# The down product of a decoder layer, its 22 rows cut into chunks of 4, 6, 6 and 6 in place of 6, 6, 6 and 4

## The chip, the core and the metric

The kernel runs on one core of a Trainium2 chip. The metric is the time on the device in microseconds (us), the median of several executions. A core has TensorE (PE, the matrix products), VectorE (DVE), ScalarE (ACT), GpSimd (POOL) and SyncE (SP), which here issues nearly all DMAs. Each works through its own instructions in order, and they wait for each other by semaphores.

## The reference, cut to what matters

One layer of a hybrid decoder over 1024 prompt tokens and 8 sample tokens: an input projection, windowed attention beside an mLSTM memory, a gated merge, and a SwiGLU feed-forward block. The change is in the last product of that block, `ff @ w_down`:

```
D_FF = 2816; D_MODEL = 1024
h = _rmsnorm(x, norm2_g)
ff = jax.nn.silu(jnp.einsum('btd,df->btf', h, w_gate)) * jnp.einsum('btd,df->btf', h, w_up)
return x + jnp.einsum('btf,fd->btd', ff, w_down)
```

## The kernel before, in words

All products take fp32 values as a rounded high part and a rest, and are made of three matmuls (high by high, high by rest, rest by high). Tensors lie channel by channel over the partitions: D_FF is `TILES` = 22 rows of 128 channels, D_MODEL is `KD` = 8 blocks of 128, and each row has 1032 tokens (three segments of 344 columns, `SEG`).

The feed-forward block first makes the 22 rows of h (the product of the silu and the up projection), one after the other, and stores each in two halves to the tensor `h_ff` in HBM. The down product then reads them back. It doesn't have room for all: there are 12 slots on chip (`self.slots`, two of tile `rw`, four of `x_a`, two of `ff_lo`, four of `x_c`), and row e lies in slot e modulo 12. So the work is cut into chunks of rows by `chunks_of()` (L128). PE goes through `self.order`: for each chunk n, the 8 output blocks m. Below, "step n.m" is block m of chunk n. A step is a sum over the rows of the chunk, 9 matmuls a row (3 products by 3 segments), into one of two sets of three PSUM banks, taken in turns (`res`). After it DVE adds the sum onto `acc[:, m, :]` (L3524). `acc` starts out as the residual `x_mid`, which SP loads in 8 DMAs (L3431), and the adds of chunk 0 wait until the block's pair of them has landed. A step may only write its banks when the add of the step before the last is done: PE waits `self.added(pe, i - 2)`.

What comes before a row can be multiplied: its load (`load_h`, L3366; the first 12 rows go out as soon as their slot is free and the row is stored; a later one waits until the last product of the chunk in which row e - 12 stood is done), a rounding on ACT (L3493), and the rest on DVE (`dve_rest`, L3506). DVE makes the rests of chunk 0 ahead of its first add, and that of row m of chunk n + 1 behind the add of step n.m.

The weights are 44 pieces of 128x512, q = 0 to 43, in the order in which PE takes them: for each chunk, first the rows' columns 0 to 511 (steps 0 to 3), then those from 512 (steps 4 to 7). SP loads them into three buffers `raw` (L305), POOL splits each into its two parts (L336, L338), in a ring of 15. A place in the ring is free when the fourth step on it (m = 3 or 7) has passed that row. From the 13th piece on, copies of the caches (512 KB each, L313) are issued between the loads. The loads, the copies and the late rows of h are all on SP's one queue, in the order of `Ffn.sp`.

In the last chunk, after step m PE turns block m - 1 of `acc` (8 transposes, L3409), ACT and DVE copy it out of PSUM and SP stores it.

Of the kernel before, what the change touches and what calls it, by code (L numbers as in the profile page):

```python
# [46 lines left out]
TILES = DFF // P  # L47
# [67 lines left out]
def weight_pieces(t):  # L115

    w_in = t["w_in"]
    cols = [x * AW + g * 512 if g != "m" else (CQM, CKM, CVM, CVM + 512)[x] for g, x in KINDS]
    cols += [CGA, CGA + 512, CGB, CGB + 512, COM, COM + 512]
    out = [[(w_in[k * P:(k + 1) * P, c:c + CW], 0)] for c in cols for k in range(KD)]  # L120
    for name, nk in (("w_att_out", 4), ("w_m_out", KD), ("w_o", KD)):
        out += [[(t[name][k * P:(k + 1) * P, c:c + CW], 0)] for c in (0, CW) for k in range(nk)]
    for tiles in chunks_of():
        out += [[(t["w_down"][e * P:(e + 1) * P, c:c + CW], 0)] for c in (0, CW) for e in tiles]
    return out


def chunks_of():  # L128


    return [range(0, 6), range(6, 12), range(12, 18), range(18, TILES)]


def cache_copies(t, o):
# [231 lines left out]
class NormInput:  # L366
# [173 lines left out]
    def sp(self, n):  # L540

        sp, core = self.core.nc.sync, self.core
        if not self.valid(n):
            return
        rows = self.rows(n)
        for v in self.halves(n):
            sp.wait_ge(self.xtd, v + 1)
            part = slice(4 * (v % 2), 4 * (v % 2) + 4)
            sp.dma_start(core.x_t[part, :, self.cols(n)].rearrange("k p c -> p k c"),
                         self.xt[:, v % 2, :].rearrange("p (k c) -> p k c", k=4)[:, :, 0:rows]).then_inc(self.x_out[v % 2], 16)  # L550
# [11 lines left out]
class Projection:  # L562
# [178 lines left out]
    def store(self, v):  # L741


        core, sp = self.core, self.core.nc.sync
        g, x, n = self.kind(v)
        for dst in self.stores(v):
            self.wait_whole(sp, v)
            sp.dma_start(dst, self.zt[0:NB if n == NT else P, v % self.Z, :]).then_inc(self.zout[v % self.Z], 16)
        if self.turned(v):
            t = self.turned_to[v]  # L750
            sp.wait_ge(self.tre, t + 1)
            sp.dma_start(core.m_tr[x, n] if g == "m" else core.a_tr[g, x, n], self.tt[:, t % 2, :]).then_inc(
                self.tout[t % 2], 16)
# [58 lines left out]
class Attention:  # L812
# [51 lines left out]
    def sp(self, u):  # L864

        core, sp = self.core, self.core.nc.sync
        for g, n in self.loads.get(u, ()):
            N = g * NT + n
            if N >= 2:
                sp.wait_ge(self.qk, 2 * N - 2)  # L870
                sp.wait_ge(self.pv, 2 * N - 4)
            self.proj.wait_turned_out(sp, g, 0, n)
            self.proj.wait_turned_out(sp, g, 1, n)
            self.proj.wait_stored(sp, g, 2, n)
            for dst, src in ((self.q[:, N % 2], core.a_tr[g, 0, n].rearrange("p (j c) -> p j c", j=4)),
                             (self.k[:, N % 3], core.a_tr[g, 1, n].rearrange("p (j c) -> p j c", j=4)),
                             (self.v[:, N % 4, :], core.a_v[g, n])):
                sp.dma_start(dst, src).then_inc(self.t_in[N % 2], 16)
# [1974 lines left out]
class Ffn:  # L2853
# [12 lines left out]
    def __init__(self, core, products, c):  # L2866
# [34 lines left out]
        self.new_out = core.store_sem("y_nout")  # L2901
        self.new = self.rs[0:NB, 0:D]
        self.chunks = chunks_of()
        self.order = [(n, m) for n in range(len(self.chunks)) for m in range(KD)]

# [518 lines left out]
    def sp(self):  # L3424
        sp, core, o = self.core.nc.sync, self.core, self.core.o
        for c in range(TILES):
            self.sp_tile(c)
        for e in range(8, 12):
            self.load_h(e)
        for k in range(KD):  # L3430
            sp.dma_start(self.acc[:, k, :], core.x_mid[k]).then_inc(self.products.x_in[k // 2], 16)  # L3431
        for n in range(len(self.chunks)):
            last = self.piece(n, 4) + len(self.chunks[n])
            core.load_weights(min(last + 12, core.taken))
            if n + 2 < len(self.chunks):
                for e in self.chunks[n + 2]:
                    self.load_h(e)
        core.load_weights(core.taken)
        y = o[0][0].rearrange("(a n p) (k c) -> k a p n c", a=2, p=P, c=P)
        for k in range(KD):  # L3440
            for half, done in enumerate((self.ya, self.yv)):
                sp.wait_ge(done, k + 1)
                sp.dma_start(y[k, half], self.turned(k, half).rearrange("p (n c) -> p n c", c=P)).then_inc(
                    self.out[k % 2], 16)
        sp.wait_ge(self.yn, 1)
        sp.dma_start(o[1].rearrange("b s d -> (b s) d"), self.new).then_inc(self.new_out, 16)
        for i in range(2):
            sp.wait_ge(self.out[i], 16 * KD)
        sp.wait_ge(self.new_out, 16)
        sp.wait_ge(core.cache_out, 16 * len(core.copies))  # L3450
# [210 lines left out]
```

## Time and profile before

| what | us |
|---|---|
| median of 3 runs | 2177.56 |
| lowest and highest of the 3 | 2169.65, 2178.44 |
| the profiled execution's own time | 2172.98 |
| its span | 2171.2 |
| PE busy in the span | 2123.0 |
| the down product, first matmul to last add's start | 1906.68 to 2163.31 |

The profile is of one execution. Times in its rows count from the start of the span. A row of the timeline merges instructions that follow each other on one engine; what stands in brackets is how long the engine was idle before, and what released it. A busy PE isn't PE at its peak, since matmuls overlap: to see how fast it goes one takes the distance between the starts of rows. PEclk is the granted TensorE clock as a share of full speed.

### The profile page before, as it was taken

How to read it: one execution, taken by the hardware profiler on the slowest of the kernel's cores; microseconds unless marked ns; L12 is line 12 of the kernel's file. 1: busy time of each engine (PE TensorE's matmuls, PEld its weight loads, DVE VectorE, ACT ScalarE, POOL GpSimd, SP SyncE). 2: the span in 40 equal slices, each digit the busy share in tenths (PEclk: the TensorE clock that was granted, in tenths of full speed). 3: DMA queues.
4: the chain of work that ended last, by engine and by line, in shares of the span. 5: the costliest groups of instructions: out<-in, count | busy, mean ns of one | idle time of the engine just before them, and what ended most of it. 6: DMA issues, size and time to landing. Idle time of an engine off the chain costs nothing.

```text
span 2171.2 us, 36185 instructions
## 1 busy us (share of the span) xinstructions
PE 2123.0 (98%) x14248; PEld 1982.6 (91%) x14248; DVE 1062.8 (49%) x2112; ACT 631.0 (29%) x1353; POOL 715.6 (33%) x636
## 2 busy tenths in 40 slices
PE   7999999999999999999999999998999999999999
PEld 6788899999877778999999999998999999989998
DVE  5675877775233432233265644496455455442222
ACT  5221465544233222333312001232322222121001
POOL 3432321232211222222062344214544544553310
PEclk9999999999999999999999999999999999999999
DMA  6625534355457834555567642315544554396712
GB/s 202 203 98 175 175 119 145 126 191 175 173 171 269 272 129 146 160 153 156 156 229 228 211 139 77 112 53 178 180 164 163 180 174 155 98 373 235 262 46 79
DMA packets 233735, 365.17 MB, mean 168 GB/s; under 512 B 39222, under 2 KB 134262, under 8 KB 230870
## 3 DMA queue, kind: packets, MB, share of 16 engines
q1 hardware_dynamic: 211534, 317.48, 44.4%
q10 hardware_dynamic: 22032, 45.38, 6.1%
q8 instruction: 113, 1.85, 0.3%
q14 instruction: 56, 0.46, 0.1%
HBM read 276.19 MB, written 174.68 MB: 208 GB/s over the span
## 4 chain that ended last, share of the span: by engine, by line
PE 53%; DVE 5%; issue 2%; DMA 1%; ACT 1%; ACTq 0%; SPq 0%; DVEq 0%
PE ps L2848 21%; PE ps L2194 17%; PE ps L361 4%; PE ps L362 4%; PE ps L363 4%; PE ps L1632 1%; DVE x_a L2544 1%; DMA h_mem<-c_ht 1%; DVE acc L3107 1%; PE ps L1407 0%; DVE x_c L2544 0%; PE ps L1624 0%; PE ps L1615 0%; PE ps L1641 0%; DVE misc L3083 0%
## 5 line engine op out<-in xcount | busy, mean ns | idle before, releaser
L336 POOL CAST whi<-raw 128x512 fp32r<-128x512 f32 x228 | 172.9, 758 | 1048.0 <-PE ps L677 429.4
L338 POOL TENSOR_TENSOR wlo<-raw,whi 128x512 fp32r<-128x512 f32 x231 | 320.7, 1389 | 35.1 <-issue 10.8
L361 PE MATMUL ps<-whi,x_a 128*128 128x512 f32 x416 | 179.2, 431 | 0.0
L362 PE MATMUL ps<-wlo,x_a 128*128 128x512 f32 x416 | 167.2, 402 | 0.0
L363 PE MATMUL ps<-whi,x_a 128*128 128x512 f32 x416 | 167.0, 401 | 0.0
L731 ACT ACTIVATE zt<-ps 128x512 f32<-128x512 f32 x104 | 62.1, 598 | 358.4 <-PE ps L363 307.8
L361 PE MATMUL ps<-whi,x_b 128*128 128x512 f32 x416 | 166.0, 399 | 0.0
L363 PE MATMUL ps<-whi,x_b 128*128 128x512 f32 x416 | 166.0, 399 | 0.0
L362 PE MATMUL ps<-wlo,x_b 128*128 128x512 f32 x416 | 165.9, 399 | 0.0
L2848 PE MATMUL ps<-x_a,whi 128*128 128x258 f32 x960 | 154.9, 283 | 1.8 <-DVE acc L2652 1.8
L2848 PE MATMUL ps<-x_c,whi 128*128 128x258 f32 x960 | 154.7, 283 | 1.5 <-POOL wlo L3041 1.5
L2194 PE MATMUL ps<-x_a,whi 128*128 128x344 f32 x792 | 148.4, 323 | 0.8 <-DVE at L1915 0.8
L3041 POOL TENSOR_TENSOR wlo<-wlo_f,whi 128x512 fp32r<-128x512 f32 x88 | 121.3, 1398 | 75.5 <-issue 71.6
L2848 PEld LDWEIGHTS ps<-x_a,whi 128*128 128x128 f32 x960 | 132.4, 190 | 2.1 <-DVE acc L2652 2.0
L2848 PEld LDWEIGHTS ps<-x_c,whi 128*128 128x128 f32 x960 | 132.2, 189 | 1.8 <-POOL wlo L3041 1.7
L2194 PEld LDWEIGHTS ps<-x_a,whi 128*128 128x128 f32 x792 | 129.6, 190 | 1.9 <-issue 1.9
L3524 DVE TENSOR_TENSOR acc<-acc,ps 128x1032 f32<-128x1032 f32 x32 | 39.3, 1229 | 183.6 <-PE ps L2194 176.2
L977 DVE CUSTOM_DVE_ANT_0 sc<-ps,misc 128x128 f32<-128x128 f32 (+1 forms) x192 | 56.0, 348 | 120.6 <-PE ps L928 92.7
L363 PEld LDWEIGHTS ps<-whi,x_a 128*128 128x128 f32 x416 | 104.4, 251 | 10.6
L363 PEld LDWEIGHTS ps<-whi,x_b 128*128 128x128 f32 x416 | 103.5, 249 | 10.3
L362 PEld LDWEIGHTS ps<-wlo,x_b 128*128 128x128 f32 x416 | 103.4, 249 | 10.2
L362 PEld LDWEIGHTS ps<-wlo,x_a 128*128 128x128 f32 x416 | 105.2, 253 | 8.1
(414 smaller groups left out, 4932.4 us busy)
## 6 DMA issues: line engine op xcount, KB each, us to landing
out<-in_cache_kv_w SPq DMA_DIRECT2D x144, 512.0 KB, 6.4
raw<-in_w_in SPq DMA_DIRECT2D x147, 256.0 KB, 4.1
a_tr<-tt SPq DMA_DIRECT2D x48, 256.0 KB, 2.0
out<-in_cache_kv_w SPq DMA_DIRECT2D x24, 508.0 KB, 5.7
raw<-in_w_down SPq DMA_DIRECT2D x44, 256.0 KB, 6.1
gates<-e_sg ACTq DMA_DIRECT2D x16, 516.0 KB, 3.7
rw<-gates ACTq DMA_DIRECT2D x16, 516.0 KB, 4.8
out<-zt SPq DMA_DIRECT2D x26, 256.0 KB
```

The lines of the kernel that those rows point to most:

```text
L336: pool.tensor_copy(self.whi[:, self.place(p), :], raw).then_inc(self.w_hi, 1)
L338: pool.tensor_tensor(self.wlo[:, self.place(p), :], raw, self.whi[:, self.place(p), :].bitcast(F32), ALU.subtract).then_inc(self.w_lo, 1)
L361: nc.tensor.matmul(out, lhs[0], rhs[0], start=start, stop=False)
L362: nc.tensor.matmul(out, lhs[0], rhs[1], start=False, stop=False)
L363: return nc.tensor.matmul(out, lhs[1], rhs[0], start=False, stop=stop)
L731: act.activation(self.zt[:, u % Z, :], ps[:, u % 2, :], ACT.Copy, scale=self.scale(u)).then_inc(self.ev, 1)
L977: ins = dve.tensor_tensor_reduce(self.sc[:, W % 2, 2 * par + j, 0:span], ps[:, 3 + par, 2 * j * P:2 * j * P + span], mask, SCALE, 3 * NEG, ...
L1632: last = pe.matmul(ps[:, bank, at], self.ww[:, self.at(h), :], self.v[:, b, h, :], start=True, stop=True)
L2194: last = nc.tensor.matmul(ps[0:m, bank + s, 0:SEG], w, x[:, s * SEG:(s + 1) * SEG], start=(k == 0 and i == 0), stop=(k == nk - 1 and i == 2))
L2848: last = core.nc.tensor.matmul(core.ps[:, bank + s, 0:Q], a, b[:, s * Q:(s + 1) * Q], start=start and i == 0, stop=stop and i == 2, skip_g ...
L3041: pool.tensor_tensor(core.wlo[:, at, :], self.source(c, x), core.whi[:, at, :].bitcast(F32), ALU.subtract).then_inc(core.a_lo, 1)
L3524: dve.tensor_tensor(seg3(acc[:, m, :]), seg3(acc[:, m, :]), self.res(n, m), ALU.add).then_inc(self.add[0], 1)
```

## The change

`chunks_of()` returns four ranges of other lengths. SP's loop over the chunks loads, behind the weights of chunk n, the rows of chunk n + 2; as chunk 2 now begins with row 10, and rows 10 and 11 are already loaded with the first 12, those two are left out there.

```
 def chunks_of():
-    return [range(0, 6), range(6, 12), range(12, 18), range(18, TILES)]
+    return [range(0, 4), range(4, 10), range(10, 16), range(16, TILES)]
...
             if n + 2 < len(self.chunks):
                 for e in self.chunks[n + 2]:
-                    self.load_h(e)
+                    if e >= len(self.slots):
+                        self.load_h(e)
```

On PE, at step 0.1 (from its second row on) and the start of step 0.2, whose first matmul carries the wait for the first add (the name in brackets is that of a semaphore used again), there stands before:

```order
L2194 MATMUL ps<-rw,whi 128x344 x6
L2194 MATMUL ps<-rw,wlo 128x344 x3
L2194 MATMUL ps<-x_a,whi 128x344 x6
L2194 MATMUL ps<-x_a,wlo 128x344 x3
L2194 MATMUL ps<-x_a,whi 128x344 x6
L2194 MATMUL ps<-x_a,wlo 128x344 x3
L2194 MATMUL ps<-x_a,whi 128x344 x6
L2194 MATMUL ps<-x_a,wlo 128x344 x3
L2194 MATMUL ps<-x_a,whi 128x344 x6
L2194 MATMUL ps<-x_a,wlo 128x344 x3
L2194 MATMUL ps<-rw,whi 128x344 [waits a_hi]
```

and now:

```order
L2194 MATMUL ps<-rw,whi 128x344 x6
L2194 MATMUL ps<-rw,wlo 128x344 x3
L2194 MATMUL ps<-x_a,whi 128x344 x6
L2194 MATMUL ps<-x_a,wlo 128x344 x3
L2194 MATMUL ps<-x_a,whi 128x344 x6
L2194 MATMUL ps<-x_a,wlo 128x344 x3
L2194 MATMUL ps<-rw,whi 128x344 [waits a_hi]
```

Two rows of 9 matmuls fewer stand in each of the two steps ahead of that wait.

On DVE, behind the last work on row 21 of h (L3250), there stands before:

```order
L3250 TENSOR_TENSOR acc<-acc 128x516
L3506 TENSOR_TENSOR rw<-rw 128x1032 x2
L3506 TENSOR_TENSOR x_a<-x_a 128x1032 x4
L3524 TENSOR_TENSOR acc<-acc,ps 128x1032
L3506 TENSOR_TENSOR ff_lo<-ff_lo 128x1032
L3524 TENSOR_TENSOR acc<-acc,ps 128x1032
```

and now:

```order
L3250 TENSOR_TENSOR acc<-acc 128x516
L3507 TENSOR_TENSOR rw<-rw 128x1032 x2
L3507 TENSOR_TENSOR x_a<-x_a 128x1032 x2
L3525 TENSOR_TENSOR acc<-acc,ps 128x1032
L3507 TENSOR_TENSOR x_a<-x_a 128x1032
L3525 TENSOR_TENSOR acc<-acc,ps 128x1032
```

The rests of rows 4 and 5 moved from ahead of the first add to behind the first and the second.

On SP's queue, where the first late rows of h are loaded (`rw` and `x_a` from `h_ff`), there stands before:

```order
L313 DMA out<-in_cache_kv_w 16x8192
L305 DMA raw<-in_w_down 128x512
L313 DMA out<-in_cache_kv_w 16x8192 x2
L3377 DMA rw<-h_ff 128x1032 x2
L3377 DMA x_a<-h_ff 128x1032 x4
L305 DMA raw<-in_w_down 128x512
```

and now:

```order
L305 DMA raw<-in_w_down 128x512
L313 DMA out<-in_cache_kv_w 16x8128
L313 DMA out<-in_cache_kv_w 16x8192
L3377 DMA rw<-h_ff 128x1032 x2
L3377 DMA x_a<-h_ff 128x1032 x2
L305 DMA raw<-in_w_down 128x512
```

They are four rows in place of six, and stand four pieces of weights (and their copies) earlier; the other two rows in `x_a` went to the next group, with those in `ff_lo` and `x_c`.

## Rows read from the trace of the kernel before

**Rows 1.** The page, busy time of PE (and the others) over the span:
```profile
PE 2123.0 (98%) x14248; PEld 1982.6 (91%) x14248; DVE 1062.8 (49%) x2112; ACT 631.0 (29%) x1353; POOL 715.6 (33%) x636
```

**Rows 2.** Chain that ended last, into the down product: start us, us, what:
```profile
1903.71 1.68 DVE acc L3250
1905.39 1.16 DVE rw L3506
1906.54 0.14 issue
```

**Rows 3.** PE's timeline, steps 0.0 and 0.1: start, us, engine, line, operation, tiles:
```profile
1906.68 2.06 PE L2194 MATMUL ps<-rw,whi 128*128 128x344 f32 x6 [5.40 <-DVE rw L3506]
...
1909.39 1.92 PE L2194 MATMUL ps<-rw,whi 128*128 128x344 f32 x6
...
1911.64 1.11 PE L2194 MATMUL ps<-x_a,whi 128*128 128x344 f32 x6
...
1914.47 1.10 PE L2194 MATMUL ps<-x_a,whi 128*128 128x344 f32 x6
```

**Rows 4.** DVE's timeline, the adds of steps 0.0, 0.1 and 0.2:
```profile
1921.51 1.23 DVE L3524 TENSOR_TENSOR acc<-acc,ps 128x1032 f32<-128x1032 f32 x1 [7.35 <-DMA acc<-x_mid]
1922.65 1.23 DVE L3506 TENSOR_TENSOR ff_lo<-ff_lo 128x1032 fp32r<-128x1032 f32 x1
1926.03 1.23 DVE L3524 TENSOR_TENSOR acc<-acc,ps 128x1032 f32<-128x1032 f32 x1 [2.15 <-PE ps L2194]
...
1934.54 1.23 DVE L3524 TENSOR_TENSOR acc<-acc,ps 128x1032 f32<-128x1032 f32 x1 [6.14 <-PE ps L2194]
```

**Rows 5.** SP's timeline, where x_mid is loaded and what stands behind it:
```profile
1910.12 4.77 SPq L3431 DMA_DIRECT2D acc<-x_mid x8
1914.94 2.81 SPq L305 DMA_DIRECT2D raw<-in_w_down x2
```

**Rows 6.** Line L3431, its first three loads of x_mid, issue to landing:
```profile
DMA to landing us min/median/max: 10.0/10.8/11.4
```

**Rows 7.** Line L3431, all eight loads:
```profile
DMA to landing us min/median/max: 10.0/12.9/16.0
```

**Rows 8.** Windows: stretch, its us, busy of each engine, PEclk, DMA share, GB/s:
```profile
1908.50:1909.40 0.90, 0.90 (x5) 0.90 (x5) 0.90 (x2) 0.90 (x2) 0.82 (x2) 0.50 1.08 371
...
1911.60:1913.00 1.40, 1.40 (x11) 1.40 (x10) 1.40 (x2) 0.00 (x0) 1.40 (x1) 1.00 1.02 405
...
1349.10:1351.00 1.90, 1.86 (x15) 1.86 (x16) 0.65 (x1) 1.07 (x1) 1.82 (x3) 1.00 0.64 182
```

**Rows 9.** PE's timeline, a shorter gap earlier in the program:
```profile
1349.14 0.75 PE L2848 MATMUL ps<-x_a,whi 128*128 128x258 f32 x4 [1.81 <-DVE acc L2652]
```

**Rows 10.** POOL's timeline, the splits of q = 10, q = 14 and q = 43:
```profile
1915.95 1.29 POOL L338 TENSOR_TENSOR wlo<-raw,whi 128x512 fp32r<-128x512 f32 x1
...
1938.05 1.29 POOL L338 TENSOR_TENSOR wlo<-raw,whi 128x512 fp32r<-128x512 f32 x1
...
2082.00 1.30 POOL L338 TENSOR_TENSOR wlo<-raw,whi 128x512 fp32r<-128x512 f32 x1
```

**Rows 11.** SP's timeline, the issue of rows 12 and 13 of h:
```profile
1977.62 1.15 SPq L3377 DMA_DIRECT2D rw<-h_ff x2
```

**Rows 12.** Line L3377, those two loads, issue to landing:
```profile
DMA to landing us min/median/max: 8.0/8.9/9.8
```

**Rows 13.** DVE's timeline, the rest of row 12, the adds of steps 1.7 and 2.7:
```profile
1989.17 1.23 DVE L3506 TENSOR_TENSOR rw<-rw 128x1032 fp32r<-128x1032 f32 x1 [2.33 <-ACT rw L3493]
...
2044.83 1.23 DVE L3524 TENSOR_TENSOR acc<-acc,ps 128x1032 f32<-128x1032 f32 x1 [7.23 <-PE ps L2194]
...
2112.93 1.23 DVE L3524 TENSOR_TENSOR acc<-acc,ps 128x1032 f32<-128x1032 f32 x1 [7.28 <-PE ps L2194]
```

**Rows 14.** Chain that ended last, one turning of a block and the last step:
```profile
2156.76 0.87 PE ps L3409 x8
2157.64 5.68 PE ps L2194 x36
```

## The prediction

> **What bounds the kernel now.** I read the page first: PE is busy in 2123.0 us, 98% of the span [rows 1], so the order of work on the other engines matters only where PE has to wait for it. The chain of waits shows where that is. In the down product it has a single entry: DVE's last work on row 21 of h, then the rest of row 0, then 0.14 us, and PE begins at 1906.68 after 5.40 us without work [rows 2, 3]. From there on it is one piece of PE after the other to the end; step 3.7 ends at 1906.68 + 256.63 = 2163.31, with only the seven turnings between steps [rows 14]. Last I read the timelines of DVE, SP and POOL over the first 50 us, asking how much room each wait of PE has now, as two steps of four rows leave less of it than two steps of six.
>
> **What the change doesn't alter.** PE's matmuls are as many as before: 22 rows x 8 blocks x 9 = 1584, each row multiplied with each block once, in either cut. What they cost a row is the same in chunks of six and of four. The adds of steps 1.7 and 2.7 are 2112.93 - 2044.83 = 68.10 us apart for 48 rows [rows 13], 1.419 a row; the last step has four rows in 5.68 us, 1.42 a row [rows 14]. There are still 32 adds, 22 rests and 8 turnings. Entry and end are also as they were: row 0 is made and stored the same way, and behind the last step stand the same add, turning and stores, so the 2171.2 - 2163.31 = 7.9 us of the end stay. A last chunk of six rows spreads the turnings and stores wider (8.51 + 0.87 = 9.4 us apart instead of 6.5), and PE waited for none of them before, so that gains nothing.
>
> **The first two steps: the one cost.** The adds of chunk 0 can't start before the residual has landed. SP issues its eight loads from 1910.12 on; everything ahead of them on the queue is the same after the change, and so is what follows directly [rows 5]. The first three take 10.0 to 11.4 us to land [rows 6], in a stretch in which the DMA engines are full (share 1.02 and 405 GB/s, [rows 8]). DVE stood idle for 7.35 us waiting for them and started the first add at 1921.51 [rows 4]. Before, PE didn't notice: step 0.1's sum was ready when its add began, at 1926.03, so step 0.2, which needs add 0.0, began just before that, some 3 us after 1922.65, when the add was over [rows 4].
>
> After the change, both steps are shorter. Step 0.0 has rows 0 to 3 and ends where its fifth row began before: the rows' starts are 1906.68, 1909.39, 1911.64, then one more row of 1.42, then 1914.47 [rows 3]. Step 0.1 takes 4 x 1.42 = 5.68 us and ends at 1920.15. Step 0.2 has to wait for add 0.0: 1921.51, plus 1.15 until an operation of this length has released PE (1905.39 to 1906.54 in [rows 2]), plus the 0.14 of [rows 2] = 1922.80. PE is idle for 1922.80 - 1920.15 = 2.65 us. That DVE makes two rests fewer ahead of the add (2 x 1.15 and more) doesn't bring it forward, since DVE is idle there anyway and a load ends the wait.
>
> After that the waits go. Step 0.2 runs to 1928.5. Its own add needs the second pair of residual blocks, which was issued within 1.9 us of the first; even the last of the eight lands at 1913.9 + 16.0 = 1929.9 [rows 7], at most 1.4 us after step 0.2 is done, and step 0.3 (5.68 us) covers that. From then on add n.m has a whole step in which to be done, 5.68 us for 1.15 of add and 1.15 of rest (up to 2.3 where POOL works beside DVE).
>
> The 2.65 us aren't given back: PE has no other wait in the rest of the product that could shrink.
>
> **What could be late further on.** With the wait, chunk 0 ends at 1922.80 + 6 x 5.68 = 1956.9, chunk 1 68.1 us later at 2025.0, chunk 2 at 2093.1. Weights: chunk 1 needs q = 8 to 13 from 1956.9 on, and all to q = 14 were split by 1939.3 before [rows 10], with nothing moved ahead of them: 17 us of room. Steps 1.4 on need q = 14 to 19 from 1991; their places are free from the end of step 0.7 at the latest, 34 us before. The last piece must be split before the second turning uses `raw`. It was split at 2083.3 [rows 10]. Now its place is free only in the third row of step 2.7, 2093.1 - 3 x 1.42 = 2088.8, three splits of 1.93 us make it about 2095, and the second turning stands behind step 3.2, at 2118 or later.
>
> Late rows: rows 12 to 15 go out at 1956.9. With the 8.0 to 9.8 us of [rows 12] they are there by 1967, and DVE comes to row 12's rest only behind the add of step 1.2, at 1983.5. Rows 16 to 21 go out at 2025.0, row 16 is there at 2035, rounded by ACT at 2036 and its rest done by 2037.3; DVE wants to make it at 2034.7, so it waits about 2 us, as it did for row 12 before (2.33 us, [rows 11, 13]), and the next add isn't due until 2042.
>
> **The sum.** +2.65 us and nothing else: 2172.98 + 2.65 = 2175.6 us for an execution like the profiled one. The three timed runs lie on both sides of that one, at 2169.65, 2177.56 and 2178.44; with it their mean is 2174.7. I put the new median at 2174.7 + 2.6 = 2177.3 us. That is by the median shown (2177.56) no change at all, and by the mechanism 0.12% slower: neither can be told by a measurement, where I take 0.5%, 11 us, as what it can tell.
>
> **Bounds of the wait.** It hangs on when the first pair of the residual lands. The load that ends the wait is the second, issued at about 1910.7 and 10.8 us on its way. With 8.1 us PE wouldn't wait at all, and a still earlier landing brings nothing more, so 0 is the lower end, though the quickest of the eight took 10.0. With the 16.0 us of the slowest the wait would be 5.2 us longer, 7.9. I take 2.65, as the loads ahead and beside are the same ones.
>
> **Rivals.**
>
> *No wait* (0.15). The first pair lands 2 to 3 us earlier than in this one profile, or step 0.0 starts later for another reason. For it: only one execution is seen. Against it: the eight landing times rise evenly from 10.0 to 16.0, as a full queue gives them. 2174.7 us.
>
> *The wait also costs the clock* (0.15). After the idle 5.40 us ahead of step 0.0, PE ran at a granted clock of 0.50, 1.2 GHz, and was back at 1.00, 2.4 GHz, by 1911.6 [rows 3, 8]. Its first two rows took 2.71 and 2.25 us instead of 1.42: 2.1 us lost. If the new gap does the same, the price is 2.65 + 2.1 = 4.8, and the time 2179.5. Against it: after a gap of 1.81 us earlier, the clock stayed at 1.00 [rows 8, 9]. The new gap lies between these two, nearer to the shorter one. The Trainium skill ("TensorE: Matmul & The Clock Gate", Part 1: The HAM clock gate) says that the point at which the clock changes varies from run to run, with the phase of the monitor; by it some executions would pay and others not. No row here shows that.
>
> *Late rows stall DVE, and DVE PE* (0.04): slower for real. DVE is in order, so a row of h that is late at its rest holds up the adds behind it, and PE two steps on. The place is row 16, in chunk 2: its rest stands ahead of the add of step 2.1, which step 2.3 (from 2050.6) waits for, so it decides from a landing about 21 us after the issue on (2050.6 less 1.15 for the add, 1.15 for the rest, 1.05 for the rounding, less 2025.0, rounded down). To lose 0.5% in all (11 us, 8 beyond the forecast), it would have to take 29 us, against 9.8 seen [rows 12] and 16.0 at the worst [rows 7]. At 29 us: 2174.7 + 2.65 + 8.2 = 2185.6. Rows 12 to 15 have more room yet.
>
> *Faster* (0.03). I find no mechanism of more than the entry's few us; it would be the spread of the runs, some 2167.
>
> The forecast has the remaining 0.63. The spread of the runs before is 8.8 us, 0.4%, larger than all of these, so the range follows from it: from the lowest run less some (2169.65 - 2.6 = 2167) to the highest plus the wait with its clock and as much again (2178.4 + 4.8 + 2.6 = 2186). Within 0.5%: 0.90; slower by more: 0.07 (late rows, and a draw of slow executions on top of the wait); faster by more: 0.03.
>
> **What would show it.** In the changed profile: step 0.0 ends by 1914.5 and 0.1 by 1920.2 from the span's start, or as far behind the first matmul of the product; then PE is idle 2 to 3 us, released by DVE's add, which was released by the DMA of x_mid; PEclk stays at 1.00 there. No other idle time of PE up to the last turning. First matmul to last add's start: 256.6 + 2.7 = 259.3 us. The forecast is wrong if that distance is 256.6 or less, if a second wait of PE appears, above all at steps 1.0, 2.3 or 3.4, or if the stages before the product, whose instructions are the same, change by more than some us.

## The result, and the profile after

The changed kernel is slower by 0.3%: over 20 runs of each the median is 2180.88 us (2175.08 to 2190.37) against 2175.03 (2169.15 to 2180.97), and the ratio is 1.003, with a 95% interval of 1.002 to 1.0039. That is 4.4 to 8.5 us, where the forecast had 2.65. The profiled execution took 2177.67 us, its span 2175.9.

PE has the same matmuls to do, and is busy for 2123.1 us in place of 2123.0. (That the two are so close is chance: in two further profiles of the changed kernel it is 2120.1 and 2125.9.) So the place to look is PE's waits. Its waits in the down product of the changed kernel (engine, line, what it waited for: us in total, times, longest):

```profile
PE ps L2194 <- DVE acc L3525: 5.8, 1, 5.8
PE ps L2194 <- DVE rw L3507: 4.9, 1, 4.9
PE ps L3409 <- DVE misc L3531: 1.1, 1, 1.1
```

The second and third stood in the profile before as well (5.4 and 1.1 us). The first is new, and it is the one that was forecast: PE ahead of step 0.2, waiting for DVE's first add. PE's timeline shows its size and what came behind it, to be read against [rows 3]:

```profile
1903.13 2.06 PE L2194 MATMUL ps<-rw,whi 128*128 128x344 f32 x6 [4.86 <-DVE rw L3507]
...
1911.57 1.11 PE L2194 MATMUL ps<-rw,whi 128*128 128x344 f32 x6
...
1923.22 2.09 PE L2194 MATMUL ps<-rw,whi 128*128 128x344 f32 x6 [5.84 <-DVE acc L3525]
...
1925.97 1.20 PE L2194 MATMUL ps<-rw,whi 128*128 128x344 f32 x6
...
1927.48 1.10 PE L2194 MATMUL ps<-x_a,whi 128*128 128x344 f32 x6
```

The wait is 5.84 us, not 2.65. Behind it the first row takes 2.75 us and the second 1.51 in place of 1.42 each: 1.4 us more, at a granted clock of 0.50, which is 1.2 GHz. The clock fell within the gap, where its mean is 0.68 (windows; PEclk is the third number from the end):

```profile
1914.00:1917.30 3.30, 3.30 (x22) 3.10 (x20) 0.00 (x0) 2.10 (x3) 0.00 (x0) 1.00 1.02 420
1917.30:1923.00 5.70, 0.09 (x1) 0.00 (x0) 1.06 (x1) 3.47 (x4) 0.00 (x0) 0.68 1.03 416
1923.20:1925.00 1.80, 1.78 (x6) 1.78 (x7) 1.80 (x2) 0.00 (x0) 0.00 (x0) 0.50 1.01 406
```

DVE's timeline, to be read against [rows 4], has the add and what ended its idle time, and the last add of the product; SP's, against [rows 5], the queue ahead of it:

```profile
1921.94 1.23 DVE L3525 TENSOR_TENSOR acc<-acc,ps 128x1032 f32<-128x1032 f32 x1 [14.02 <-DMA acc<-x_mid]
...
2168.02 1.23 DVE L3525 TENSOR_TENSOR acc<-acc,ps 128x1032 f32<-128x1032 f32 x1 [7.54 <-PE ps L2194]
```

```profile
1896.73 7.74 SPq L305 DMA_DIRECT2D raw<-in_w_down  x3
1904.52 0.43 SPq L3359 DMA_DIRECT2D h_ff<-misc  x1
...
1910.13 5.18 SPq L3431 DMA_DIRECT2D acc<-x_mid  x8
```

The add starts at nearly the same time as before (1921.94 against 1921.51), and so does the issue of x_mid (1910.13 against 1910.12). But PE entered the product 3.55 us earlier in this execution, at 1903.13. Measured from the first matmul, the residual's add came 18.8 us in, and 14.8 before. The whole product, from the first matmul to the start of the last add, took 2168.02 - 1903.13 = 264.9 us in place of 256.6: 8.3 more, of which 5.84 are the wait, 1.4 the clock behind it, and 0.65 the first four rows (8.44 us against the 7.79 of [rows 3], as the clock came back later); 0.4 are left over. The earlier entry takes 3.55 off that again, which leaves the 4.7 between the spans.

What held x_mid back can be followed in the chain of waits, which no longer runs along PE here. Pieces of it, in order of time:

```profile
1892.52 6.01 DMA raw<-in_w_down
...
1901.98 2.15 POOL wlo L338
1904.15 0.33 SPq L305
...
1910.13 0.44 SPq L3431
1910.57 0.05 issue
1910.62 11.22 DMA acc<-x_mid
```

SP may load weight piece q only when POOL has split q - 3. Three such loads stand in SP's queue ahead of x_mid, so a slow landing of a weight there delays loads that have nothing to do with it. They held the queue for 7.74 us here, and in the profile before for 5.46:

```profile
1899.73 5.46 SPq L305 DMA_DIRECT2D raw<-in_w_down  x3
```

### The profile page after: what moved, and what is told of

Same layout as the page of the kernel before. It is cut to its first block, busy times and chain, and to the rows that moved or that the text cites. A ratio compares the mean times of both kernels' runs of the same rounds, so it can differ in the third digit from the quotient of the medians.

```text
span 2175.9 us, 36185 instructions
## 1 busy us (share of the span) xinstructions
PE 2123.1 (98%) x14248; PEld 1982.7 (91%) x14248; DVE 1064.6 (49%) x2112; ACT 630.9 (29%) x1353; POOL 714.8 (33%) x636
## 4 chain that ended last, share of the span: by engine, by line
PE 51%; DVE 5%; DMA 2%; issue 2%; POOL 1%; ACT 1%; SPq 0%; DVEq 0%; ACTq 0%; POOLq 0%
PE ps L2848 20%; PE ps L2194 16%; PE ps L361 4%; PE ps L362 4%; PE ps L363 4%; PE ps L1632 1%; DMA h_mem<-c_ht 1%; DVE acc L3107 1%; DMA acc<-x_mid 1%; PE ps L1407 0%; DVE x_c L2544 0%; POOL wlo L338 0%; DMA raw<-in_w_down 0%; DVE x_a L2544 0%; PE ps L1624 0%
## 5 line engine op out<-in xcount | busy, mean ns | idle before, releaser
L363 PEld LDWEIGHTS ps<-whi,x_b 128*128 128x128 f32 x416 | 103.5, 249 | 10.3
L361 PEld LDWEIGHTS ps<-whi,x_b 128*128 128x128 f32 x416 | 103.6, 249 | 9.9
```

Of the source, the lines that this page charges most:

```text
L361: nc.tensor.matmul(out, lhs[0], rhs[0], start=start, stop=False)
L363: return nc.tensor.matmul(out, lhs[1], rhs[0], start=False, stop=stop)
```

## The experiments

All ratios are to runs of the kernel before on the same chip, with 95% intervals. "Distance" is that from the first matmul of the product to the start of the last add (256.6 us in the profile before); "add 0.0" is the start of DVE's first add, counted from the first matmul too. The ratios come from many executions, the three columns behind them from one profile each.

| kernel | ratio | wait ahead of 0.2, us | add 0.0 | distance |
|---|---|---|---|---|
| changed, profile above | 1.003 (1.002 to 1.0039) | 5.84 | 18.8 | 264.9 |
| changed, second run | 1.0021 (1.0007 to 1.0035) | 2.16 | 14.6 | 259.4 |
| changed, third (one execution) | | 3.20 | 15.6 | 261.9 |
| before, again (one execution) | | none | 14.4 | 257.1 |
| 6, 4, 6, 6 | 0.9999 (0.9986 to 1.0013) | none | 14.7 | 256.5 |
| changed, x_mid early | 1.0004 (0.9989 to 1.002) | none | 8.2 | 257.0 |
| before, x_mid early | 1.0001 (0.9989 to 1.0014) | none | 11.4 | 257.2 |
| changed, weights behind | 1.0002 (0.9989 to 1.0014) | none | 12.0 | 256.7 |
| before, x_mid late | 1.0031 (1.0019 to 1.0043) | 4.94 | 23.0 | 263.7 |
| 5, 6, 6, 5 | 1.0065 (1.0046 to 1.0084) | none | 15.0 | 271.8 |
| 5, 6, 6, 5, other pairs | 1.0003 (0.9993 to 1.0012) | 0.66 | 15.8 | 257.8 |
| entry reordered, 6, 6, 6, 4 | 0.9986 (0.9975 to 0.9997) | none | 9.5 | 255.3 |
| entry reordered, 4, 6, 6, 6 | 0.9979 (0.9966 to 0.9992) | none | 6.6 | 255.9 |

**Is it the first chunk or the last?** One kernel has the first chunk of before and the last one of after:

```
-    return [range(0, 4), range(4, 10), range(10, 16), range(16, TILES)]
+    return [range(0, 6), range(6, 10), range(10, 16), range(16, TILES)]
```

> Chunks of 6, 4, 6 and 6: the first chunk as before the change, the last one as after it. Theory (the loss is all at the start: steps 0.0 and 0.1 got shorter, the landing of the residual x_mid did not come earlier, and PE waits in front of step 0.2 for the first add and then runs its first rows at 1.2 GHz): the wait is gone or at most 2 us, the distance from the first matmul of the product to the start of the last add is 256 to 259 us, and the time is that of the kernel before, ratio 0.999 to 1.001. Rival (something further on costs: the last chunk of six rows with its turnings, or rows of h that go out later): the distance stays at 262 us or more and the ratio at about 1.003, with no wait in front of step 0.2.

Measured: 0.9999, no wait ahead of step 0.2, a distance of 256.5. Though its second chunk has four rows and the last one six, no loss is measured. The loss belongs to steps 0.0 and 0.1. DVE's first add still waits for x_mid, but PE doesn't wait for it:

```profile
1923.19 1.23 DVE L3525 TENSOR_TENSOR acc<-acc,ps 128x1032 f32<-128x1032 f32 x1 [7.16 <-DMA acc<-x_mid]
```

**Taking the wait away in the changed kernel.**

```
             for e in range(2, 6):
                 self.load_h(e)
+            self.done(sp, TILES - 1, 4)
+            for k in range(2):
+                sp.dma_start(self.acc[:, k, :], core.x_mid[k]).then_inc(self.products.x_in[k // 2], 16)
             core.load_weights(core.last + 8)
...
-        for k in range(KD):
+        for k in range(2, KD):
```

> The changed kernel, with the loads of the first two blocks of x_mid moved forward on SP's queue, behind the load of row 5 of h and ahead of three loads of weights that wait for POOL. Theory: they land before step 0.1 ends, PE doesn't wait ahead of step 0.2, the clock stays at 2.4 GHz there, and the distance from first matmul to last add's start is 256 to 258 us; the ratio to the kernel before is 0.999 to 1.001, so the whole loss of 0.3% goes. Rival (the shorter chunk costs in another way, or the DMA engines are simply full and something else comes late in x_mid's place): a wait of 3 us or more elsewhere, ratio 1.002 to 1.003.

Measured: 1.0004, no wait, distance 257.0. The add now waits for PE, not for a load:

```profile
1917.98 1.23 DVE L3528 TENSOR_TENSOR acc<-acc,ps 128x1032 f32<-128x1032 f32 x1 [4.87 <-PE ps L2194]
```

The same edit in the kernel before:

> The kernel before, with the same two loads of x_mid moved forward. Theory: with six rows a step the wait was mostly hidden, by 3 us in the profile of before and by about -1 us in an execution timed like that of the changed kernel, so almost nothing is left to gain: ratio 0.998 to 1.000. Rival (moving the loads forward helps or harms by itself, by what it does to the weights and the rows of h behind them): a ratio off 1 by more than 0.2% here, which would then stand in the run of the changed kernel with early loads as well.

Measured: 1.0001. Moving the loads changes nothing that can be measured by itself, and the kernel before had nothing to gain from it. So what the edit gave the changed kernel is the wait.

**Putting the wait into the kernel before**, chunks untouched:

```
-        for k in range(KD):
+        for k in (2, 3, 4, 5, 6, 7, 0, 1):
             sp.dma_start(self.acc[:, k, :], core.x_mid[k]).then_inc(self.products.x_in[k // 2], 16)
```

> The kernel before, chunks of 6, 6, 6 and 4 untouched; of the eight loads of x_mid the first two (blocks 0 and 1) are issued last instead of first, about 3.5 us later. Theory (the first add, and with it step 0.2, hangs on their landing): add 0.0 starts at the time of the last landing, some 20 us behind the first matmul, PE waits 2 to 4 us ahead of step 0.2 though nothing of the chunks was changed, and the distance from first matmul to last add's start grows from 256.6 to 259 to 262 us; ratio 1.001 to 1.003. Rival (the chunk lengths themselves cost): no wait, ratio 1.000.

Measured: 1.0031, the loss of the change itself. The wait and the low clock stand in the same place:

```profile
1905.64 2.06 PE L2194 MATMUL ps<-rw,whi 128*128 128x344 f32 x6 [5.43 <-DVE rw L3506]
...
1929.89 2.09 PE L2194 MATMUL ps<-rw,whi 128*128 128x344 f32 x6 [4.94 <-DVE acc L3524]
```

```profile
1929.90:1932.60 2.70, 2.70 (x9) 2.70 (x10) 2.70 (x3) 0.00 (x0) 2.69 (x2) 0.50 0.27 112
```

The first add came later than expected (23.0 us in, not some 20), the wait is 0.9 us above its range, and the two rows behind it took 4.80 us in place of 2.84, which the expectation left out again. So the distance, 263.7, is 1.7 us beyond what was expected.

**What makes x_mid late?** In the changed kernel the three loads of weights that stand ahead of it were taken away there; they go out with the others, behind x_mid.

```
             for e in range(2, 6):
                 self.load_h(e)
-            core.load_weights(core.last + 8)
```

> The changed kernel, with the three loads of weights q = 8 to 10 taken from ahead of the last stores of h on SP's queue; they go out behind x_mid. Theory (x_mid is issued late because these loads hold the queue while POOL waits for weights to land): x_mid is issued 1 to 4 us earlier against the end of the tiles, DVE's first add starts 14 us or less behind the first matmul in place of 18.8, the wait ahead of step 0.2 is 0 to 3 us in place of 5.8, ratio 1.000 to 1.002. Rival (the queue is free in time anyway, since SP waits for DVE's last half of row 21, and the DMA engines' load sets the landing): no change, 1.003.

Measured: 1.0002. x_mid goes out 1.1 us behind the first matmul (7.0 in the profile of the changed kernel, 3.4 before), the add starts 12.0 us in, and PE doesn't wait:

```profile
1917.84 1.23 DVE L3524 TENSOR_TENSOR acc<-acc,ps 128x1032 f32<-128x1032 f32 x1 [8.67 <-DMA acc<-x_mid]
```

```profile
1907.00 4.58 SPq L3430 DMA_DIRECT2D acc<-x_mid  x8
```

The eight loads took 9.3 to 16.4 us to land, as in the other profiles. So what moved is their issue, and not how long they were on their way, as the rival had it. The chunks of 4, 6, 6 and 6 can thus be had at no measured loss by deleting one line.

**How constant is the wait?** The changed kernel was profiled twice more and the one before once more.

> The changed kernel once more, for a second profile. Theory: the wait ahead of step 0.2 is the time of add 0.0 less the end of step 0.1, two things on separate chains, so its size moves from execution to execution: add 0.0 starts 14 to 19 us behind the first matmul, the wait is 2 to 7 us; where it is over 4 us the clock falls to 1.2 GHz behind it. Ratio 1.002 to 1.004. Rival (the distance is fixed, and the 14.8 us of before and 18.8 us of after come from the change): 18.8 again within 0.5 us.

> The changed kernel a third time, one look, for the spread of the wait: theory and rival as for its second profile.

> The kernel before, unchanged, for a second profile. Theory: add 0.0 starts anywhere from 14 to 19 us behind the first matmul, as in the changed kernel; from 17.9 us on PE would wait in this kernel too (step 0.1 ends 19.2 us in). Rival (the change delays the residual's landing): 14.8 again, within 0.5 us.

Measured: 2.16 and 3.20 us in the changed kernel, add 0.0 at 14.6 and 15.6; 14.4 in the one before. x_mid was issued 3.1 and 3.6 us behind the first matmul in these two profiles of the changed kernel, much as in the two of the one before (3.4 and 2.5), and 7.0 only in the first. The second and the third profile of the changed kernel:

```profile
1901.91 2.06 PE L2194 MATMUL ps<-rw,whi 128*128 128x344 f32 x6 [5.44 <-DVE rw L3507]
...
1917.83 1.22 PE L2194 MATMUL ps<-rw,whi 128*128 128x344 f32 x6 [2.16 <-DVE acc L3525]
```

```profile
1907.73 2.06 PE L2194 MATMUL ps<-rw,whi 128*128 128x344 f32 x6 [5.77 <-DVE rw L3507]
...
1924.57 1.22 PE L2194 MATMUL ps<-rw,whi 128*128 128x344 f32 x6 [3.20 <-DVE acc L3525]
```

The clock stayed at 1.00 behind the gap of 2.16 us and fell to 0.50 behind the one of 3.20, there not at once but in the second row:

```profile
1917.90:1919.40 1.50, 1.50 (x10) 1.50 (x11) 1.50 (x2) 0.00 (x0) 0.00 (x0) 1.00 1.01 405
```

```profile
1924.60:1926.10 1.50, 1.50 (x9) 1.50 (x10) 1.50 (x2) 0.00 (x0) 0.00 (x0) 0.97 1.03 416
1926.10:1928.70 2.60, 2.60 (x11) 2.60 (x10) 1.85 (x2) 0.00 (x0) 0.00 (x0) 0.50 1.02 404
```

The expectation had the clock fall behind a wait of over 4 us; it fell behind 3.20. The rival for the changed kernel, 18.8 again, is out. But 18.8 is the outlier of the three, and the spread of 14 to 19 rests on it; for the kernel before, the rival (14.8 again, within 0.5) is met by 14.4, and the spread isn't shown there. The kernels of 6, 4, 6, 6 and of 5, 6, 6, 5 have the same queue ahead of x_mid, and their adds stand at 14.7, 15.0 and 15.8, so seven of eight profiles lie from 14.4 to 15.8.

The mean distance of the three profiles of the changed kernel is 262.1, 5.2 above the 256.9 of the two of before: 3.7 are the mean wait, 1.0 the mean price of the clock behind it (1.4, 0 and 1.6), and 0.5 are small differences that I didn't follow. The timed medians are 5.85 apart. Which waits the executions that were only timed had isn't known.

**Five rows a chunk.** This was meant as a half dose.

```
-    return [range(0, 4), range(4, 10), range(10, 16), range(16, TILES)]
+    return [range(0, 5), range(5, 11), range(11, 17), range(17, TILES)]
```

> Chunks of 5, 6, 6 and 5. Theory: steps 0.0 and 0.1 are together 2.84 us shorter than before the change and as much longer than after it, so in an execution timed like the changed kernel's profile the wait ahead of step 0.2 is 5.84 - 2.84 = 3.0 us, in one timed like the profile before it is 0; the ratio lies between, 1.000 to 1.002, and the clock may or may not fall. Rival (a cost by the last chunk's length): about half of it too, 1.0015, but with no wait ahead of step 0.2.

Theory and rival both missed: 1.0065, twice the loss, and not at the start: PE didn't wait ahead of step 0.2. The profile has one large wait of PE, ahead of step 2.0, and the chain and DVE's timeline tell why (waits, chain, timeline):

```profile
PE ps L2194 <- DVE acc L3525: 11.9, 1, 11.9
```

```profile
2037.77 8.33 DMA x_a<-h_ff
2046.10 0.02 issue
2046.12 1.07 ACT x_a L3494
```

```profile
2020.76 1.23 DVE L3525 TENSOR_TENSOR acc<-acc,ps 128x1032 f32<-128x1032 f32 x1 [6.13 <-PE ps L2194]
2047.22 1.23 DVE L3507 TENSOR_TENSOR x_a<-x_a 128x1032 fp32r<-128x1032 f32 x1 [25.23 <-ACT x_a L3494]
```

DVE stands at the rest of row 16 for 25 us, behind add 1.5, with adds 1.6 and 1.7 behind it, and step 2.0 needs add 1.6. Row 16 was loaded long ago (issued by 1972.9, and landed within 8.8 us), but its slot, 4, shares a semaphore with slot 5, and ACT waits for both loads; that of row 17 goes out only when chunk 1 is done. With even boundaries both slots of a pair belong to one chunk. The test pairs the slots the other way, in the load and in ACT's wait:

```
-        sp.dma_start(self.slots[slot][:, 1, :].bitcast(F32), core.h_ff[e]).then_inc(self.h_in[slot // 2][0], 16)
+        sp.dma_start(self.slots[slot][:, 1, :].bitcast(F32), core.h_ff[e]).then_inc(
+            self.h_in[(slot + 1) % 12 // 2][0], 16)
...
-            landed, before = self.h_in[slot // 2]
-            act.wait_ge(landed, before + 32 * (e // len(self.slots) + 1))
+            landed, before = self.h_in[(slot + 1) % 12 // 2]
+            act.wait_ge(landed, before + {0: 16, 11: 32, 12: 48, 21: 48}.get(e, 32 * (e // len(self.slots) + 1)))
```

> Chunks of 5, 6, 6 and 5 as before, with the slots paired otherwise on the semaphores of their loads: slots 3 and 4, and 5 and 6, share one in place of 4 and 5. Theory (the loss of 0.65% of 5, 6, 6, 5 is row 16 of h, in slot 4, whose wait also covers the load of row 17 in slot 5, which goes out only when chunk 1 is done; DVE then stands 25 us at its rest with two adds behind it): the wait of 11.9 us ahead of step 2.1 or thereabouts goes, with the rows run at 1.2 GHz behind it, and the ratio falls from 1.0065 to 1.000 to 1.002. Rival (five rows cost in another way): it stays above 1.004.

Measured: 1.0003, and the 11.9 us are gone. What is left is the half dose that was looked for: 0.66 us of wait ahead of step 0.2. With add 0.0 at 15.8 us in, four rows a step would by my estimate wait some 3.5 (0.66 and two rows of 1.42; the third profile of the changed kernel had 3.20 at 15.6) and six none.

**A version that beats both.** PE's idle time at the entry (4.8 to 6.5 us in the profiles so far), and the low clock behind it, come from the order on ACT and DVE: row 0's rest is queued behind the finishing of row 21, which nobody needs soon. Rows 0 to 5, and then x_mid's first blocks, are loaded ahead of further weights; ACT rounds chunk 0's rows ahead of its last silu; SP also issues x_mid's blocks 2 and 3 ahead of the last store of row 21; DVE does this:

```
         self.dve_ha(c)
+        if not more:
+            self.dve_rest(0)
         self.dve_c12(c)
+        if not more:
+            self.dve_rest(1)
         self.dve_scale(c, self.hb, 1, "c12")
...
-        self.dve_last(TILES - 1)
-        for e in self.chunks[0]:
+        for e in self.chunks[0][2:]:
             self.dve_rest(e)
+        self.dve_last(TILES - 1)
```

> The kernel before in its chunks of 6, 6, 6 and 4, with the entry reordered: rows 0 to 5 of h, then blocks 0 and 1 of x_mid, are loaded ahead of the weights q = 6 on; ACT rounds the rows of chunk 0 ahead of its last silu of row 21, and DVE makes the rests of rows 0 and 1 around its last sum of row 21 and finishes row 21 behind the rests of chunk 0. Theory (PE stands idle 5 to 6 us at the entry only since the rest of row 0 is queued behind the finishing of row 21, and loses about 2 us more of full clock): the gap ahead of step 0.0 falls to under 2.5 us, the clock stays at 2.4 GHz, no wait ahead of step 0.2; ratio 0.9965 to 0.999, with a loss of up to 3 us where rows 2 to 5 have not landed. Rival (the DMA engines are full there, the rows land no earlier, and PE waits row by row for the same sum): 1.000.

> The changed kernel's chunks of 4, 6, 6 and 6 with the reordered entry (four rows of h rounded ahead of the last silu, their rests around and ahead of the last work on row 21, blocks 0 and 1 of x_mid loaded early). Theory (once the residual is there in time, the chunk lengths don't matter): gap ahead of step 0.0 about 1.2 us, no wait ahead of step 0.2, distance from first matmul to last add's start 255 to 256 us, ratio 0.9975 to 0.9997, the same as the reordered entry with 6, 6, 6 and 4. Rival (four rows a step leave too little room): a wait of 1 us or more in steps 0.1 to 0.4, ratio 1.000.

Measured: 0.9986 with 6, 6, 6 and 4, and 0.9979 with 4, 6, 6 and 6, with both intervals below 1. The intervals overlap: which cut is better can't be told, and with the residual in time it makes no difference that was measured. PE's gap at the entry is 1.23 and 1.42 us. The second kernel has one small new wait, 0.23 us for POOL's split of a weight. The entry of the first, and the clock in its first rows:

```profile
1901.12 1.18 PE L2194 MATMUL ps<-rw,whi 128*128 128x344 f32 x6 [1.23 <-DVE rw L3521]
```

```profile
1901.10:1904.00 2.90, 2.79 (x16) 2.56 (x17) 2.90 (x4) 2.30 (x3) 0.00 (x0) 1.00 0.99 356
```

## Why the prediction was wrong, point by point

- *What bounds the kernel, and what the change leaves alone:* right. No wait of PE appeared behind step 0.2, and the last chunk, the late rows and the turnings cost nothing that was measured (6, 4, 6, 6 at 0.9999).
- *The place and the cause of the one cost:* right, and shown from both sides. Loading x_mid earlier removes the loss (1.0004 and 1.0002), and loading it later in the kernel before makes it (1.0031).
- *"Step 0.1 ... ends at 1920.15 ... add 0.0: 1921.51 ... = 2.65 us":* this is the term that was mis-sized. It took the distance from PE's entry to the landing of x_mid as fixed, from one execution. They hang on two chains: the entry on the finishing of row 21, x_mid on SP's queue, where weight loads wait for POOL and POOL for earlier weights. The waits measured are 5.84, 2.16 and 3.20 us, 3.7 in the mean. Two of the three lie near 2.65, in executions timed much like the one that it was read from; the first profile, with 5.84, is timed otherwise. The sentence "I take 2.65, as the loads ahead and beside are the same ones" is where it failed: the same instructions, but they don't take the same time. The upper bound of 7.9 held, and nothing of the room up to it went into the sum.
- *The clock:* given 0.15, with no price in the sum. That is the second half of the failure. It fell in two of the three profiles, and cost 1.4 us in the first and 1.6 in the third. "Nearer to the shorter one" compared a gap of 2.65 us with 1.81 and 5.40; the real ones were in part longer, and 3.20, still nearer to 1.81, was enough. The price of 1.4 brings 2.65 to 4.1, just below the 4.4 at the lower end of what was measured.
- *The sum:* by the profiles' distances the loss is 5.2 us, nearly all of it wait and clock, against 2.65. It was called no change to be measured; 20 runs of each do tell 0.3% from none. The time, 2180.88, lay inside the range, but the range was made wide by the spread of the runs, so that is no merit of the mechanism. The mechanism said slower, and the text should have said that, with its full size, instead of "no change at all".
- *Rivals:* no wait (0.15) didn't occur in three profiles, and faster (0.03) not either. Late rows of h that stall DVE and through it PE (0.04) didn't occur in the changed kernel, but in the 5, 6, 6, 5 kernel they did, in the way described, for 11.9 us, released by a semaphore shared by two loads rather than by a slow landing. My check of rows 12 to 21 didn't look at which loads a wait covers; that it came out right for 4, 6, 6, 6 is luck, owed to even boundaries. The threshold in it was also summed wrong: its terms give 22.2 us, not about 21.
- *What would show it:* "256.6 + 2.7 = 259.3 us" was met by the second profile (259.4) and missed by the first (264.9) and third (261.9). The sign that the stages before the product shouldn't change "by more than some us" was of little use: PE entered the product at 1903.13, 1901.91 and 1907.73 in the three profiles of one kernel.

Still open is why the three loads of weights held the queue for 7.74 us in the first profile of the changed kernel, against 5.46 to 6.01 in its other two and the two of the kernel before; only one of three has it, and nothing was tried on that. How often it happens isn't known either.

## What to carry to other kernels

When a step is shortened, find what its length was covering, and take the distance between the two chains that meet there from several executions, not from one: if they have separate causes, the wait is a distribution, and its mean can lie well off the one sample (3.7 us here, where 2.65 was forecast). Put the price of the clock into the sum where a new idle time of PE may come near one that cost it: here 3.20 us did, and 2.16 didn't. A load that must be there at the start of a stage shouldn't stand in a queue behind loads that wait for another engine; and where two loads share a semaphore, the earlier one lands, for whoever waits, with the later one.

## What the runs showed of the hardware that was not expected

Idle gaps of PE and the clock behind them: 1.23, 1.42 and 2.16 us left it at 1.00; 3.20 us let it fall to 0.50, but only 1.5 us after PE had begun again; 4.94 and 5.84 us had it at 0.50 at once (windows behind each gap; all but that of 1.42 are shown above). The eight loads of x_mid, 516 KB each, took 8.9 to 16.8 us to land with the DMA engines full (share 1.01 to 1.04; five profiles of the two kernels).
